# Strassen products for the convolution values, queries and keys of the even layer

## The edit

The four query and key tiles and the two value tiles (576 matmuls of 320 columns) become three cycles of `head_strassen`, one for the values and one for each pair of queries and keys. A cycle multiplies seven combinations of 512 x 256 weight blocks with seven blocks of `h` (four sums `H1` to `H4`, made once, and three plain blocks), 24 matmuls each, and adds the products up in PSUM and in copies (`head_partials` on ScalarE, `head_out` on VectorE). VectorE also makes the sums of `h` (`h_add`, `h_sum_low`), those of the weight blocks (`head_add`) and three low parts of each cycle (`head_lo`). The natural tiles follow one another, and the taps are dealt out anew (`CUTS`).

```diff
+H_DVE = (T2, T1, T4)
+NATURAL = [T_HEADS + 6 * i_ + b_ for i_ in range(2) for b_ in range(2, 6)]
...
 for t_ in range(N_TILES):
+    if t_ == T_VAL:
+        for s_ in range(3):
+            BLOCKS += [("h", s_, i_) for i_ in range(7)]
+            RAW_SEQ += [("h", s_, i_) for i_ in (B11, T1, B22, B21)]
+    if T_VAL <= t_ < T_WR and t_ not in NATURAL:
+        continue
     layer_ = 0 if T_MLP0 <= t_ < T_QKV else 1
...
-G_HEADS = G_VAL + 8
-G_PAIR = 28
-G_WR = G_HEADS + 2 * G_PAIR
+G_HEADS = G_VAL + 3 * 14
+G_WR = G_HEADS + 8 * NT
...
+        def head_source(s, i):
+            if i in (T2, T3):
+                rows = (qk_first, qk_first, qk_second)[s][:].rearrange("p e r n -> p (e r) n")
+                return rows[:, :, 0:256] if i == T2 else rows[:, :, HALF:HALF + 256]
+            return raw(("h", s, B21 if i == T4 else i)).rearrange("p (k n) -> p k n", n=256)
...
+            def head_block(s, i):
+                row, col = {B11: (0, 0), T1: (0, 1), B22: (1, 1), B21: (1, 0)}[i]
+                c0 = 256 * col if s == 0 else 1024 + 512 * col + 256 * (s - 1)
+                load_raw(("h", s, i), even_w_in[0, 512 * row:512 * (row + 1), c0:c0 + 256].rearrange("(k p) n -> p k n", p=P))
+            for i in (B11, T1, B22, B21):
+                head_block(0, i)
             sp.wait_ge(xsq_done, NT)
             load_ada(0)
             load_ada(1)
+            for i in (B11, T1, B22):
+                head_block(1, i)
             load_ada(2)
             load_ada(3)
-
-            for i in range(2):
...
+            def block_product(key, width, nk, bank, m, operand, opens):
+                w = weights(key, width)
+                for k in range(nk):
+                    (aH, aL), (bH, bL) = [x[:, k, m * P:(m + 1) * P] for x in w], operand(k)
+                    for p_, (a_, b_) in enumerate(((aH, bH), (aH, bL), (aL, bH))):
+                        last = nc.tensor.matmul(ps[:, bank, 0:HALF], a_, b_, start=(opens and k == 0 and p_ == 0),
+                                                stop=(k == nk - 1 and p_ == 2), skip_group_check=not opens)
+                last.then_inc(acc_full, 1)
...
-            for t in (2, 3):
-                free = lambda n, t=t: pe.wait_ge(act_free, 8 if n == 3 else n + 1) if t == 2 else pe.wait_ge(dve_free, V_VAL + n + 1)
-                tile_t(t, hH, hL, free, None, {0: [lambda t=t: strips(2 * t - 4)], 2: [lambda t=t: strips(2 * t - 3)]})
...
+            def head_strassen(s):
+                H1, H2, H3, H4 = (lambda k, i=i: [h_sum_hi[i][:, k, :], h_sum_lo[i][:, k, :]] for i in (1, 2, 3, 4))
+                def one(i, operand, bank, m, opens=True):
+                    block_product(("h", s, i), 256, 4, bank, m, operand, opens)
+                wait_low(pe, "h", s, B11)
+                for m in range(2):
+                    if s == 0:
+                        pe.wait_ge(act_free, 6 + m)
+                    elif s == 1:
+                        pe.wait_ge(dve_free, V_VAL + 7 + m)
+                    else:
+                        pe.wait_ge(h_last, 1 + m)
+                    one(B11, A11, 6 + m, m)
+                if s == 0:
+                    strips(0)
+                wait_low(pe, "h", s, T2)
+                pe.wait_ge(h_sum_ready, 1)
+                for m in range(2):
+                    pe.wait_ge(h1_done, 2 * s + 1 + m)
+                    one(T2, H2, 6 + m, m, False)
+                wait_low(pe, "h", s, T3)
+                pe.wait_ge(h_sum_ready, 2)
+                for m in range(2):
+                    pe.wait_ge(h2_done, 2 * s + 1 + m)
+                    one(T3, H3, 6 + m, m, False)
+                strips((1, 4, 6)[s])
+                wait_low(pe, "h", s, T1)
+                pe.wait_ge(h_sum_ready, 3)
+                for m in range(2):
+                    if s == 0:
+                        pe.wait_ge(act_free, 8)
+                    else:
+                        pe.wait_ge(h_out, 6 * s - 3 + m)
+                    one(T1, H1, m, m)
+                wait_low(pe, "h", s, B22)
+                pe.wait_ge(h_sum_ready, 4)
+                for m in range(2):
+                    pe.wait_ge(h_out, 6 * s + 1 + m)
+                    one(B22, H4, m, m, False)
+                strips((2, 5, 7)[s])
+                wait_low(pe, "h", s, B21)
+                for m in range(2):
+                    if s:
+                        pe.wait_ge(h_out, 6 * s - 1 + m)
+                    one(B21, A12, (2, 5)[m], m)
+                wait_low(pe, "h", s, T4)
+                for m in range(2):
+                    pe.wait_ge(h3_done, 2 * s + 1 + m)
+                    one(T4, A22, 6 + m, m, False)
+                if s == 0:
+                    strips(3)
+            for s in range(3):
+                head_strassen(s)
...
+            def head_partials(s, out, groups, done):
+                for m in range(2):
+                    act.wait_ge(acc_full, G_VAL + 14 * s + groups + m)
+                    nc.scalar.activation(out[:, m, :], ps[:, 6 + m, 0:HALF], ACT.Copy).then_inc(done, 1)
+            def head_cycle(s):
+                g = G_VAL + 14 * s
+                if s == 1:
+                    act.wait_ge(dve_free, V_VAL + 6)
+                elif s:
+                    act.wait_ge(h_out, 6 * s)
+                head_partials(s, head1, 1, h1_done)
+                if s == 0:
+                    h_sum_split(1, 4)
+                head_split(s, T1, g)
+                head_split(s, B22, g + 2)
+                head_partials(s, head2, 3, h2_done)
+                head_split(s, B21, g + 4)
+                if s == 0:
+                    h_sum_split(4, 8)
+                head_partials(s, (qk_first, qk_second)[s - 1][:, :, 1, HALF:] if s else val3, 5, h3_done)
+                head_split(s, T4, g + 6)
+                if s < 2:
+                    head_split(s + 1, B11, g + 8)
+                    head_split(s + 1, T2, g + 10)
+                    head_split(s + 1, T3, g + 12)
+                else:
+                    split(NATURAL[0], g + 8, (0,))
+                    split(NATURAL[0], g + 10, (1,))
+                if s:
+                    wait_low(act, "h", s, T3)
+                    for m in range(2):
+                        act.wait_ge(acc_full, g + 13 + m)
+                        nc.scalar.activation((qk_first, qk_second)[s - 1][:, m, 0, HALF:], ps[:, 6 + m, 0:HALF],
+                                             ACT.Copy).then_inc(h_last, 1)
+            head_split(0, B11, G_GATE + 6)
             gate_out(6)
             gate_out(7)
-            split(3, G_GATE + 8)
-            split(4, G_GATE + 12)
-
-            def decay_tables(head, e):
+            h_sum_split(2, 6)
+            head_split(0, T2, G_GATE + 6)
+            h_sum_split(3, 5)
+            head_split(0, T3, G_GATE + 8)
+            head_cycle(0)
...
+            head_cycle(1)
+            decay_tables(0)
+            head_cycle(2)
...
+                if key[0] == "h":
+                    wHs, wLs = weights(key, 256)
+                    for ks in (slice(0, 2), slice(2, 4)):
+                        last = nc.gpsimd.tensor_tensor(wLs[:, ks], head_source(*key[1:])[:, ks], wHs[:, ks].bitcast(F32),
+                                                       ALU.subtract)
+                    last.then_inc(wl_done, 1)
+                    return
...
+            def h_add(out, a, b, op=ALU.add, waits=0):
+                if waits:
+                    dve.wait_ge(h_total, waits)
...
+            def h_sum_low(i, count):
+                dve.wait_ge(h_split_done, count)
+                nc.vector.tensor_tensor(h_sum_lo[i][:], h_raw[i][:], h_sum_hi[i][:].bitcast(F32),
+                                        ALU.subtract).then_inc(h_sum_ready, 1)
...
+            def head_lo(s, i):
+                key = ("h", s, i)
+                wHs, wLs = weights(key, 256)
+                dve.wait_ge(wh_done, BLOCK_AT[key] + 1)
+                nc.vector.tensor_tensor(wLs, head_source(s, i), wHs.bitcast(F32), ALU.subtract).then_inc(hw_low, 1)
...
+            def head_out(s, b, m):
+                bank, done = ((m, h3_done), (m, h2_done), ((2, 5)[m], h1_done))[b]
+                dve.wait_ge(acc_full, G_VAL + 14 * s + 7 + 2 * b + m)
+                dve.wait_ge(done, 2 * s + 1 + m)
+                if s:
+                    out = (qk_first, qk_second)[s - 1][:, m, 1 if b < 2 else 0, HALF:] if b == 0 else \
+                        (qk_first, qk_second)[s - 1][:, m, 1 if b < 2 else 0, 0:HALF]
+                    add = out if b == 0 else (head2, head1)[b - 1][:, m, :]
+                else:
+                    out = add = (val3, head2, head1)[b][:, m, :]
+                nc.vector.tensor_tensor(out, ps[:, bank, 0:HALF], add, ALU.add).then_inc(h_out, 1)
...
+                if j == 2:
+                    dve.wait_ge(h_ready, 8)
+                    h_add(h_raw[2][:], *first_h(0, 0))
+                    h_add(h_raw[3][:], *first_h(0, 1))
...
+            dve.wait_ge(h_ready, 16)
```

(271 more changed lines are left out.)

124 lines of the change are left out of this document (47 added, 77 removed).

## The computation

```python
u_val, u_gate, q, k, v, g = split(h @ w_in, idx)      # 512, 512, 512, 512, 1024, 1024 columns
z = u_val * sigmoid(u_gate)
conv_out = silu(layernorm(depthwise_conv(z, width=31) + b_dw) * ln_g + ln_b)
o, s_fin = bi_retention(q * 128 ** -0.5, k, v, log_gamma, s0)   # 4 heads, chunks of 128
y = concatenate([conv_out, silu(g) * layernorm(o)]) @ w_out
```

## The kernel as it stood

| what | value |
| --- | --- |
| profiled execution, time | 1531.19 us |
| its span | 1529.3 us |
| TensorE busy / VectorE busy | 1499.2 us (98%) / 1208.6 us (79%) |
| ScalarE busy / GpSimd busy | 708.8 us (46%) / 604.0 us (39%) |
| matmuls | 11658 |
| granted TensorE clock | 0.998 of full speed |
| first multiply of values with the gate (`zp`) | starts at 63.6 us |
| last tap of the convolution | starts at 318.4 us |
| VectorE busy in 90 to 120 / 120 to 150 / 150 to 180 us | 20.47 / 26.16 / 17.95 us |
| VectorE busy in 180 to 210 / 210 to 240 / 240 to 270 us | 22.29 / 25.47 / 24.96 us |

### Its profile

How to read it: one execution, slowest core, us unless ns; L and a number is a source line. 1 busy time by engine, 2 the same in 40 slices (tenths; PEclk the granted TensorE clock), 3 DMA queues, 4 the chain that set the end, 5 groups by cost and what they waited for, 6 DMA issues and landing times. The chain is left out here.

```text
span 1529.3 us, 28267 instructions
## 1 busy us (share of the span) xinstructions
PE 1499.2 (98%) x11658; PEld 1462.3 (96%) x11658; DVE 1208.6 (79%) x1925; ACT 708.8 (46%) x1162; POOL 604.0 (39%) x390
## 2 busy tenths in 40 slices
PE   8999999999999999999999999999999999999998
PEld 7999999999999999999999999999999999999998
DVE  5348678666799987897897888773599999999995
ACT  5323333334444554455455534653454445545563
POOL 0233313314323755665564253101322475447531
PEclk9999999999999999999999999999999999999999
DMA  9455334213233435433445121001222222322222
GB/s 327 162 175 170 98 95 168 74 44 117 90 126 111 139 125 180 135 127 125 139 138 164 36 84 63 29 1 56 73 66 70 83 70 77 103 83 70 84 83 83
DMA packets 121119, 162.18 MB, mean 106 GB/s; under 512 B 4640, under 2 KB 83488, under 8 KB 120992
## 3 DMA queue, kind: packets, MB, share of 16 engines
q1 hardware_dynamic: 119760, 159.34, 32.2%
q10 hardware_dynamic: 1232, 1.05, 0.2%
HBM read 156.44 MB, written 3.93 MB: 105 GB/s over the span
## 5 line engine op out<-in xcount | busy, mean ns | idle before, releaser
L2051 POOL TENSOR_TENSOR wL<-raw,wH 128x512 fp32r<-128x512 f32 x184 | 294.4, 1626 | 700.9 <-ACT wH L1475 484.4
L1180 PE MATMUL ps<-fx,wH 128*128 128x320 f32 x1344 | 297.5, 310 | 3.0 <-DVE held L2644 2.8
L1180 PEld LDWEIGHTS ps<-fx,wH 128*128 128x128 f32 x1344 | 224.1, 188 | 6.2 <-issue 5.9
L1180 PE MATMUL ps<-fx,wL 128*128 128x320 f32 x672 | 207.6, 309 | 0.0
L756 PE MATMUL ps<-hH,wH 128*128 128x320 f32 x576 | 181.4, 315 | 1.9 <-DVE hL L2137 1.3
L756 PE MATMUL ps<-hH,wL 128*128 128x320 f32 x576 | 178.0, 309 | 0.0
L756 PE MATMUL ps<-hL,wH 128*128 128x320 f32 x576 | 177.9, 309 | 0.0
L2051 POOL TENSOR_TENSOR wL<-raw_high,wH 128x512 fp32r<-128x512 f32 x92 | 130.5, 1445 | 95.7 <-ACT wH L1475 78.8
L756 PE MATMUL ps<-wH,hH 128*128 128x256 f32 x560 | 162.1, 289 | 2.4 <-DVE hL L2137 2.1
L756 PE MATMUL ps<-wL,hH 128*128 128x256 f32 x560 | 158.3, 283 | 0.0
L756 PE MATMUL ps<-wH,hL 128*128 128x256 f32 x560 | 158.3, 283 | 0.0
(11 more groups left out here) (305 smaller groups left out, 3853.5 us busy)
## 6 DMA issues: line engine op xcount, KB each, us to landing
ada<-in_ada_w SPq DMA_DIRECT2D x40, 1024.0 KB, 5.9
raw<-in_mlp_w SPq DMA_DIRECT2D x64, 512.0 KB, 3.7
raw_high<-in_mlp_w SPq DMA_DIRECT2D x64, 512.0 KB, 3.8
raw<-in_even_w_in SPq DMA_DIRECT2D x28, 512.0 KB, 5.8
pre_w<-in_ada_w SPq DMA_DIRECT2D x16, 512.0 KB, 9.2
raw<-in_odd_w_qkv SPq DMA_DIRECT2D x10, 512.0 KB, 3.7
raw<-in_even_w_out SPq DMA_DIRECT2D x8, 512.0 KB, 3.6
raw<-in_odd_w_o SPq DMA_DIRECT2D x6, 512.0 KB, 3.5
```

What stands on the lines that cost most here:

```text
L1180: last = nc.tensor.matmul(ps[:, bank, 0:HALF], a_, b_, start=(opens and k == 0 and p_ == 0), stop=(k == nk - 1 and p_ == 2), skip_group_ch ...
L2051: last = nc.gpsimd.tensor_tensor(wL[:, at % 4, cs], source(key)[:, cs], wH[:, at % 4, cs].bitcast(F32), ALU.subtract)
```

## On the chip

Change in run time: +0.99%.

The changed kernel takes 1548.04 us (median of 4 runs, 1545.24 to 1548.88) against 1531.76 us for the kernel before (median of 4): a ratio of 1.0099, 95% interval 1.0087 to 1.0111. It is about 16 us slower, where 6 us faster was forecast. In the profiled executions the span went from 1529.3 to 1545.4 us.

The account below looks back on a forecast made before the run. TensorE was taken to bound the kernel where the change acts. 1533.3 us less 10.4 us for matmuls saved, plus 5 us of new waits, gave 1527.9 us; the prediction was 1527.5 us, range 1521 to 1537.

Parts of the forecast that it names:

- 72 matmuls less at 0.145 us give 10.4 us: TensorE, values to heads: two transposed tiles take 192 matmuls, a seven-product cycle 168; three cycles save 72, or 10.4 us.
- A weight pass of 1024 columns on VectorE costs 1.22 us, about 50 us more work in all, so VectorE has room in total: VectorE over the stretch: sums, low parts and h passes roughly 42 us, 18 outputs some 8 us; three quarters to nine tenths busy.
- The first cycle loses 4 us: First cycle: TensorE waits 2 to 3 us after the first product, about 1 us before the third; 4 us taken as lost.
- The second and third cycle and the heads lose 1 us: Later cycles and heads: products of 3.5 us leave VectorE just enough time; 1 us lost in all.
- The strongest way to the other side: VectorE late through three cycles and first head: 5 us per cycle, 2 us in heads, 1540 us; chance of slower 0.16.

## Looking back

### Why the prediction was wrong

The forecast was 1527.5 us (range 1521 to 1537); the kernel took 1548.0 us. The main cause: VectorE stands in TensorE's path in the three seven-product cycles, and there its passes over two operands in SBUF wait for GpSimd's subtractions of low parts beside them, so that passes of 655 to 1280 columns take 1.7 to 2.2 times as long. With GpSimd's subtractions in the cycles cut to 8 of 256 columns the kernel took 1527.3 us, and with VectorE's outputs put ahead of work that is not yet needed as well, 1522.5 us, 8.9 us faster than before. The traces show one VectorE instruction kept out by one of GpSimd's: taps cut to 32 columns, which take 0.18 us alone, took 1.3 us beside a subtraction and ended 0.05 us behind it. The Trainium skill, SBUF — State Buffer, section SBUF: two separate sides, says that VectorE, when it has two SBUF inputs, and a GpSimd operation that reads SBUF take a shared pair of ports by an exclusive lock, and that the other one fully blocks. The traces agree with it, by these 1.3 us.

- **72 matmuls less at 0.145 us give 10.4 us.** Right. With the lateness removed TensorE was busy 10.1 us less, and the kernel 8.9 us faster.
- **A weight pass of 1024 columns on VectorE costs 1.22 us, about 50 us more work in all, so VectorE has room in total.** This is the first step that failed, in the price and not in the total. VectorE was busy 55.8 us more in the whole kernel (1208.6 to 1264.4 us), near to the 50 us, and from 55 to 318 us it had been 65% busy, less than the three quarters that were assumed. But the price was read from passes that ran alone. Beside GpSimd such passes took 2.3 us, those of 1280 columns 2.6 us instead of 1.5 us, and ten taps 13.35 us instead of 8.20 us, and in the cycles TensorE waited for them. With GpSimd's subtractions cut VectorE was busy 20.1 us less (1264.4 to 1244.3 us). The kernel before already had taps beside GpSimd (0.96 us in the mean, 0.87 us at the least), but nothing waited for VectorE then.
- **The first cycle loses 4 us: 2 to 3 us ahead of the second product and about 1 us ahead of the third.** These two waits were there, 1.3 and 1.3 us. The sum for the early products was hit partly by luck, since a third wait of 1.5 us stood ahead of the first product, for a low part from GpSimd, whose two subtractions took 4.33 us beside VectorE; it was not forecast. Missed above all was one of 6.0 us, ahead of the fifth product: that product adds up in the PSUM bank of the fourth, so VectorE has to take the bank's content out first (0.48 us), and this output stood in its program behind the sum T4, a round trip to ScalarE and T4's low part. The chain was followed only as far as the third product. The 6.0 us fell to 2.5 us with the output moved ahead, to 1.9 us with GpSimd's subtractions cut, and to nothing with both. With the outputs moved ahead in all cycles the kernel took 1538.9 us, 9.1 us less; moved in the first cycle alone, 1544.6 us, because the later waits grew.
- **The second and third cycle and the heads lose 1 us.** The heads lost 0.3 us. The two cycles lost 10.0 us (4.6, 3.0 and 2.4 us), again for the outputs and for one low part behind taps. With 19 of the first 20 taps on 32 columns these waits fell to 0.3 us and the kernel took 1532.9 us.
- **The clock was left out.** The granted clock fell behind the long waits of all three cycles, to 0.50 (1.2 GHz) at the lowest, and this cost about 9 us: of the 10.4 us of saving only 1.1 us were left in TensorE's busy time, and for the same matmuls it was busy 9.0 us less where the long waits were gone (1498.1 to 1489.1 us). A single wait of 6.6 us put into the kernel before made it 11.0 us slower. The Trainium skill, TensorE: Matmul & The Clock Gate, section What's actually happening, has the clock at 1.2 GHz when TensorE has been idle; the trace agrees, with a granted clock of 0.50 in the 5 us behind that wait.

The sum as measured in the profiled executions: 17.2 us more idle time, less 1.1 us of busy time, is 16.1 us. The strongest way to the other side was named as VectorE running late through all cycles, with 1540 us; that was what happened in the cycles, though not in the heads, but it was given too little weight (0.16 for slower) and a price without GpSimd and without the clock.

Left open is whether a kernel that does all the work can keep the 9 us: the best one measured that does is the one with the outputs moved ahead, 1538.9 us, and no run moved GpSimd's subtractions to another engine or another time.

### What to carry to other kernels

Before VectorE work is put on TensorE's path, look at what GpSimd does in the same microseconds, and price the VectorE instructions from the rows that ran beside it, not from those that ran alone. When a product adds up in a bank that another engine must first empty, put that short output ahead of everything in the engine's program that is not needed sooner. And price a long wait of TensorE above its length, since the clock behind it can be halved: 6.6 us of waiting cost 11.0 us here (10.0 us in the profiled executions), and in the changed kernel 16.0 us of waits of 2.4 us and more came with about 9 us of slower matmuls.

### What the runs showed of the hardware

- VectorE instructions with two operands in SBUF do not merely slow down beside GpSimd's subtractions, they stand still, one for each subtraction: of six taps of 32 columns beside four subtractions four took 1.3 us each, the other two 0.40 us together. So a short instruction loses as much as a long one: 1.3 us instead of 0.2 us for 32 columns, 2.3 us instead of 1.2 us for 1024. The additions that take one operand from PSUM did not wait: 0.48 us at 85.87 us beside GpSimd, while the two multiplies behind it, with both operands in SBUF, took 2.19 us there and 0.56 us without GpSimd.
- GpSimd is slowed in turn: four subtractions of 512 columns took 5.12 us beside taps of 32 columns, 7.56 us beside taps of 655 and 8.72 us beside passes of 1024 and 1280 columns.
- After one wait of 6.6 us TensorE started 21 matmuls in the next full 5 us at clock 0.50, and then 59 and 60 at full clock. In the changed kernel no lower clock followed waits of 1.5 us and less. From about 2 us on the length alone does not tell: the clock of the next 5 us was 1.00 behind the wait of 2.5 us with the outputs moved in all cycles, and fell behind the same wait with them moved in the first alone (0.67 in 82 to 87 us). With GpSimd's subtractions cut it was 0.76 behind a wait of 1.9 us (82 to 87 us) and 1.00 behind one of 2.0 us (142 to 147 us).
